# First tiles loaded and multiplied in halves, block by block, with the sum of exponents kept in PSUM

## The edit

- The own rows (tile 0) and tile 1 are loaded in halves from a tensor of their own, and the key weights in five loads instead of four, each contiguous in memory, in the order in which the blocks need them; ScalarE and VectorE split in that order.
- TensorE multiplies block by block: tile 0 and tile 1 take turns over the 8 blocks, where before half of tile 0, half of tile 1, the rest of tile 0 and the rest of tile 1 followed one another. 4 products of ones stand behind the own half instead of 12, and none within.
- Tile 0's remainder goes into another buffer, so that the own rows can be scaled and split for the queries out of the copy on chip; their second load is gone, and so is the queue's wait ahead of the tables. VectorE rounds them in place of ScalarE.
- The turned gate columns and the gate products leave the bank of the exponents (for columns of the key banks), and the exponents add up in that bank over the tiles: from tile 2 on four matmuls add what is missing for the tile before (its logs times ones less the table) and this tile's own later tokens onto what is there. VectorE's running sum (`gate_sum`) and the unsplit logs of tile 3 are gone.
- Loads: tile 2 comes ahead of `h` and the constants. ScalarE's list rounds tile 4 ahead of tile 1's gate logs.

```diff
-WHOLE_LOGS = (3,)
...
-KEY_LOADS = ((0, 2), (2, 4), (4, 6), (6, 8))
-
-KEYS_AHEAD = 4
-
-ONES_FIRST, ONES_BEHIND_OWN = 18, 12
-ONES_BEFORE = {2: 1}
+KEY_LOADS = ((0, 1), (1, 2), (2, 4), (4, 6), (6, 8))
+
+ONES_FIRST, ONES_BEHIND_OWN = 18, 4
...
-                return own_x[:, :], a0_hi[:, :], a0_lo[:, :]
+                return own_x[:, :], a0_hi[:, :], k2_lo[:, 0:2, :].rearrange("p a c -> p (a c)")
...
+        def turned_at(n):
+
+            return slice(KEY_A, KEY_A + P), n % 3
+
+        def gate_at(n):
+
+            return ps[:, GATE_BANK, 0:GK_COLS] if n == 0 else ps[:, 3 + n % 3, GK_COLS:2 * GK_COLS]
+
+        def parts_of(n):
+
+            return slice(n % 2 * GK_COLS, (n % 2 + 1) * GK_COLS)
...
-            sp.dma_start(own_x[:, :], xt_in[0, :, :]).then_inc(own_loaded, 16)
-            for i, (lo, hi) in enumerate(KEY_LOADS):
-                sp.dma_start(w_raw[:, lo * KEY_COLS:hi * KEY_COLS], wk_in[:, lo * KEY_COLS:hi * KEY_COLS]).then_inc(wk_loaded[i], 16)
-                if hi == KEYS_AHEAD:
-                    load_xt(1)
+            def load_keys(i):
+                lo, hi = KEY_LOADS[i]
+                cols = (hi - lo) * KEY_COLS
+                sp.dma_start(w_raw[:, lo * KEY_COLS:hi * KEY_COLS],
+                             wk_in[P * lo * KEY_COLS:P * hi * KEY_COLS].rearrange("(p c) -> p c", c=cols)).then_inc(wk_loaded[i], 16)
+
+            def load_half(n, i, loaded):
+                sp.dma_start(xt_slot(n)[0][:, HALVES[i]], first_in[n, i, :, :]).then_inc(loaded, 16)
+
+            load_half(0, 0, own_loaded)
+            load_keys(0)
+            load_half(1, 0, xt_loaded[0])
+            load_keys(1)
+            load_keys(2)
+            load_half(0, 1, own_half_loaded)
+            load_half(1, 1, second_half_loaded)
+            load_keys(3)
+            load_keys(4)
+            load_xt(2)
             sp.dma_start(h[:, :], x_in).then_inc(h_loaded, 16)
-            sp.dma_start(consts[:, :], consts_in[:, 0:C_TABLES]).then_inc(consts_loaded, 16)
+            sp.dma_start(consts[:, :], consts_in[:, 0:C_TABLES]).then_inc(h_loaded, 16)
             sp.dma_start(wg_raw[0:GATE_ROWS, :], wg_in).then_inc(wg_loaded, 16)
-            for n in range(2, XT_SLOTS + 1):
-                load_xt(n)
-                load_rows(n - 1)
+            load_rows(1)
+            load_xt(3)
+            load_rows(2)
             sp.dma_start(rope_t[:, :, :, :], rope_in).then_inc(rope_loaded, 16)
-            sp.wait_ge(k_done, 1)
-            sp.dma_start(own_x[:, :], xt_in[0, :, :]).then_inc(own_reloaded, 16)
             sp.dma_start(tables[:, 0:C_DM - C_TABLES], consts_in[:, C_TABLES:C_DM]).then_inc(tables_loaded, 16)
             load_rows(XT_SLOTS)
...
-            for i in range(2):
-                own_hi_of(i)
-            for i, (lo, hi) in enumerate(KEY_LOADS):
-                act.wait_ge(gains_loaded, 16)
-                act.wait_ge(wk_loaded[i], 16)
-                for kt in range(lo, hi):
-                    copy(key_part(w_hi, kt), key_part(w_raw, kt), gains[:, G_MIX + kt:G_MIX + kt + 1]).then_inc(wk_hi_ready, 1)
-                if hi == KEYS_AHEAD:
-                    halves_hi_of(1)
-            act.wait_ge(h_loaded, 16)
-            act.wait_ge(consts_loaded, 16)
+            own_hi_of(0)
+            key_hi_of(0)
+            half_hi_of(1, 0)
+            key_hi_of(1)
+            key_hi_of(2)
+            own_hi_of(1)
+            half_hi_of(1, 1)
+            key_hi_of(3)
+            key_hi_of(4)
+            half_hi_of(2, 0)
+            half_hi_of(2, 1)
+            act.wait_ge(h_loaded, 32)
...
-            for n in range(2):
-                if n:
-                    gate_ln(0)
-                glr_of(n)
-                halves_hi_of(n + 2)
-                row_norm(n + 1)
+            glr_of(0)
+            row_norm(1)
+            gate_ln(0)
+            glr_of(1)
+            half_hi_of(3, 0)
+            half_hi_of(3, 1)
+            xt_hi_of(4)
             gate_ln(1)
+            row_norm(2)
+            key_decay(1)
             glr_of(2)
-            scaled_hi()
-            key_decay(1)
-            xt_hi_of(4)
             row_norm(3)
             gate_ln(2)
+            glr_of(3)
             split_to(3)
             for n in range(3, TILES):
                 k2_hi_of(n - 2)
-                glr_of(n)
+                if n > 3:
+                    glr_of(n)
...
             def scale_own():
-                dve.wait_ge(own_reloaded, 16)
-                dve.wait_ge(k_done, 1)
+                dve.wait_ge(xt_lo_ready, 1)
                 blocks = own_x[:, :].rearrange("p (k t) -> p k t", k=KT)
                 V.tensor_tensor(blocks, blocks, gains[:, G_MIX:G_MIX + KT].unsqueeze(2).broadcast_to([P, KT, P]), ALU.mult)\
                     .then_inc(own_scaled, 1)
-            def scaled_lo():
-
+            def split_own():
+
+                dve.wait_ge(own_scaled, 1)
+                dve.wait_ge(k_done, 1)
+                V.tensor_copy(a0_hi[:, :], own_x[:, :]).then_inc(scaled_hi_ready, 1)
                 dve.wait_ge(scaled_hi_ready, 1)
                 V.tensor_tensor(a0_lo[:, :], own_x[:, :], a0_hi[:, :].bitcast(F32), ALU.subtract).then_inc(scaled_lo_ready, 1)
...
-            def gate_sum(n):
-
-                dve.wait_ge(la_ready, n + 1)
-                if n > 2:
-                    dve.wait_ge(la_sum_ready, n - 2)
-                if n - 1 in WHOLE_LOGS:
-                    dve.wait_ge(e_done, n - 1)
-                V.tensor_tensor(la[:, (n + 1) % 2, GK_COLS:2 * GK_COLS], la[:, n % 2, GK_COLS:2 * GK_COLS], la_of(n), ALU.add)\
-                    .then_inc(la_sum_ready, 1)
...
+            own_lo_of(0)
+            key_lo_of(0)
+            half_lo_of(1, 0)
+            key_lo_of(1)
+            key_lo_of(2)
+            own_lo_of(1)
+            half_lo_of(1, 1)
+            key_lo_of(3)
+            key_lo_of(4)
+            half_lo_of(2, 0)
+            half_lo_of(2, 1)
+            scale_own()
             gate_weights()
-            dve.wait_ge(consts_loaded, 16)
-            for n in range(3):
-                if n >= 1:
-                    glr_t_of(n - 1)
-                    halves_lo_of(n + 1)
-                if n == 2:
-                    scale_own()
-                if n >= 1:
-                    log_gate(n - 1)
-                if n == 1:
-                    decayed_keys(0)
-                if n == 2:
-                    dve.wait_ge(tables_loaded, 16)
-                    V.tensor_copy(later[:, 0:P], mixer_table(C_SUF, P))
-                    split_logs(1)
-                    dve.wait_ge(rope_loaded, 16)
-                    decayed_keys(1)
+            dve.wait_ge(h_loaded, 32)
+            glr_t_of(0)
+            decayed_keys(0)
+            split_own()
+            log_gate(0)
+            half_lo_of(3, 0)
+            glr_t_of(1)
+            half_lo_of(3, 1)
+            xt_lo_of(4)
+            log_gate(1)
+            dve.wait_ge(tables_loaded, 16)
+            V.tensor_copy(later[:, 0:P], mixer_table(C_SUF, P))
+            V.tensor_tensor(later[:, P:2 * P], ones[:, :], mixer_table(C_SUF, P), ALU.subtract)
+            split_logs(1)
+            dve.wait_ge(rope_loaded, 16)
+            decayed_keys(1)
             glr_t_of(2)
...
             def turn_glr(n):
                 pe.wait_ge(glr_ready, n + 1)
-
-                if n:
-                    pe.wait_ge(la_ready, n)
+                cols, bank = turned_at(n)
+                T.transpose(ps[0:GATE_ROWS, bank, cols], glr[:, n % 2, :, :].rearrange("p q c -> p (q c)"), ident)\
+                    .then_inc(glr_turned, 1)
+
+            def gates(n):
+                pe.wait_ge(glr_t_ready, n + 1)
+                T.matmul(gate_at(n), glr_t[0:GATE_ROWS, n % 2, :], wg[0:GATE_ROWS, :],
+                         start=True, stop=True).then_inc(z_done, 1)
+
+            def exponents(n):
+
+
+
+                dst = ps[:, GATE_BANK, 0:GK_COLS]
                 if n > 1:
                     pe.wait_ge(ee_ready, n - 1)
-                T.transpose(ps[0:GATE_ROWS, GATE_BANK, 0:P], glr[:, n % 2, :, :].rearrange("p q c -> p (q c)"), ident)\
-                    .then_inc(glr_turned, 1)
-
-            def gates(n):
-                pe.wait_ge(glr_t_ready, n + 1)
-                T.matmul(ps[:, GATE_BANK, 0:GK_COLS], glr_t[0:GATE_ROWS, n % 2, :], wg[0:GATE_ROWS, :],
-                         start=True, stop=True).then_inc(z_done, 1)
-
-            def exponents(n):
-
-                dst = ps[:, GATE_BANK, 0:GK_COLS]
-                if n in WHOLE_LOGS:
-                    pe.wait_ge(tables_loaded, 16)
-                    pe.wait_ge(la_ready, n + 1)
-                    pe.wait_ge(la_sum_ready, n - 2)
-                    T.matmul(dst, mixer_table(C_SUF, P), la_of(n), start=True, stop=False)
-                    T.matmul(dst, ones[:, :], la[:, n % 2, SUMS], start=False, stop=True).then_inc(e_done, 1)
-                    return
```

(223 more changed lines are left out.)

2 lines of the change are left out of this document (removed).

## The computation

```python
proj = rmsnorm(x, g) @ w_in            # q, k, v, g_lr, gate of GLA; q, k, v, gate of retention
log_a = log_sigmoid(g_lr @ w_gate + b_gate) / 16      # per token and key column, from a rank-16 product
bcum = cumsum(log_a, within chunks of 64 tokens)
contrib = einsum('jk,jv->kv', k * exp(b_last - bcum), v)   # a chunk's part of the state
state = exp(b_last) * state + contrib                      # carried over the chunks
...
h = h + cross_attention(rmsnorm(h), rmsnorm(mem)); h = h + squared_relu_mlp(rmsnorm(h)); rmsnorm(h)
```

## Where the time went without the edit

| | before |
|---|---|
| median of 3 runs | 337.8 us (337.73 to 338.53) |
| profiled execution, its own time | 338.46 us |
| its span (cores: 334.4 to 336.6) | 336.6 us |
| granted TensorE clock of the cores | 0.996 to 1.000 |
| PE busy | 328.2 us, 97% |
| DVE busy | 264.9 us, 79% |
| ACT busy | 233.9 us, 69% |
| DMA | 79.43 MB, mean 236 GB/s |

### Its profile

The page is one execution under the profiler, slowest core; times in us unless marked ns, Lnnn a source line. Parts: engine busy times, 40 slices in busy tenths (PEclk is TensorE's granted clock), DMA queues, the critical chain, the costliest instruction groups (busy, mean ns, idle before and its releaser), DMA issues.

```text
span 336.6 us, 4930 instructions; the slowest of 8 cores (334.4 to 336.6 us)
## 1 busy us (share of the span) xinstructions
PE 328.2 (97%) x1902; PEld 285.4 (85%) x1902; DVE 264.9 (79%) x329; ACT 233.9 (69%) x338; POOL 9.7 (3%) x11
## 2 busy tenths in 40 slices
PE   8999999999999999999999999999999999999993
PEld 7998999997788888899998888877788888888883
DVE  0658999998779874997898675977988997897754
ACT  2678988776478645647785495667689977797713
POOL 0000000000000018100000000000000000000000
PEclk9999999999999999999999999999999999999998
DMA  6999995249610020649799959939999999999401
GB/s 166 318 328 321 337 328 173 99 156 291 237 55 1 2 100 26 249 156 296 227 331 320 354 202 303 327 121 313 334 331 340 349 346 345 334 350 349 160 1 62
DMA packets 13383, 79.43 MB, mean 236 GB/s; under 512 B 1616, under 2 KB 2096, under 8 KB 5296
## 3 DMA queue, kind: packets, MB, share of 16 engines
q1 hardware_dynamic: 13072, 78.90, 69.6%
q10 hardware_dynamic: 288, 0.22, 0.2%
HBM read 78.59 MB, written 0.52 MB: 235 GB/s over the span
## 4 chain that ended last, share of the span: by engine, by line
PE 86%; DMA 4%; ACT 3%; DVE 2%; SPq 2%; issue 1%; DVEq 0%
PE ps L1549 26%; PE ps L1551 26%; PE ps L1550 25%; DMA xr_raw<-xr_in 4%; PE ps L1741 3%; PE ps L1773 2%; DVE w_parts L1073 1%; SPq L584 1%; ACT gate L756 1%; PE ps L1781 1%; PE ps L1803 1%; SPq L577 1%; PE ps L1619 0%; PE ps L1794 0%; SPq L587 0%
## 5 line engine op out<-in xcount | busy, mean ns | idle before, releaser
L647 ACT ACTIVATE w_parts<-w_raw 128x2048 fp32r<-128x2048 f32 x40 | 75.5, 1907 | 0.1
L1073 DVE TENSOR_TENSOR w_parts<-w_raw,w_parts 128x2048 fp32r<-128x2048 f32 x24 | 54.7, 2286 | 7.1 <-ACT w_parts L647 7.0
L1549 PE MATMUL ps<-w_parts,a_hi 128*128 128x512 f32 (+1 forms) x132 | 51.6, 391 | 0.4 <-DVE w_parts L1073 0.2
L1550 PE MATMUL ps<-w_parts,a_hi 128*128 128x512 f32 x120 | 46.8, 390 | 0.0
L647 ACT ACTIVATE w_hi<-w_raw 128x2048 fp32r<-128x2048 f32 x22 | 41.6, 1909 | 1.3 <-DMA w_raw<-w_in 1.3
L1550 PE MATMUL ps<-w_raw_lo,a_hi 128*128 128x512 f32 (+1 forms) x100 | 38.1, 381 | 0.0
L1549 PE MATMUL ps<-w_hi,a_hi 128*128 128x512 f32 x88 | 35.0, 398 | 0.2
L1073 DVE TENSOR_TENSOR w_raw_lo<-w_raw,w_parts 128x2048 fp32r<-128x2048 f32 x15 | 33.8, 2283 | 1.4 <-ACT w_parts L647 1.4
L1549 PE MATMUL ps<-w_parts,xt_hi 128*128 128x272 f32 x112 | 32.5, 290 | 0.0
L1551 PE MATMUL ps<-w_parts,xt_raw_lo 128*128 128x272 f32 x112 | 31.8, 284 | 0.0
L1550 PE MATMUL ps<-w_parts,xt_hi 128*128 128x272 f32 x112 | 31.8, 284 | 0.0
(11 more groups left out here) (240 smaller groups left out, 736.7 us busy)
## 6 DMA issues: line engine op xcount, KB each, us to landing
w_raw<-w_in SPq DMA_DIRECT2D x62, 1024.0 KB, 11.9
xt_raw<-xt_in SPq DMA_DIRECT2D x7, 512.0 KB, 8.1
xr_raw<-xr_in SPq DMA_DIRECT2D x7, 512.0 KB, 9.5
w_raw<-wk_in SPq DMA_DIRECT2D x4, 528.0 KB, 10.5
own_x<-xt_in SPq DMA_DIRECT2D x2, 512.0 KB, 6.7
mem_raw<-mem_in SPq DMA_DIRECT2D x1, 1024.0 KB, 5.1
h<-x_in SPq DMA_DIRECT2D x1, 512.0 KB, 12.7
gfin<-gfin_in SPq DMA_DIRECT2D x1, 512.0 KB, 22.4
```

Of the source, the lines that this page charges most:

```text
L647: return A.activation(dst, src, ACT.Copy, scale=scale)
L1073: V.tensor_tensor(lo_of(u), raw_of(u), hi_of(u).bitcast(F32), ALU.subtract).then_inc(w_lo_ready, 1)
L1549: T.matmul(dst, a_hi, b_hi, start=start, stop=False)
L1550: T.matmul(dst, a_hi, b_lo, start=False, stop=False)
```

## On the chip

Change in run time: +0.98%.

| | before | after |
|---|---|---|
| median | 338.37 us | 341.8 us |
| ratio | | 1.0098, 95% interval 1.0081 to 1.0115 |
| profiled execution, its own time | 338.46 us | 342.08 us |
| span of its slowest core (all cores) | 336.6 us (334.4 to 336.6) | 340.3 us (336.1 to 340.3) |
| PE busy on it | 328.2 us | 327.7 us |

The change makes the kernel slower by 1.0%, some 3.3 us. (One run of the changed kernel, in which a whole die ran at a lower clock to the end, is left out of the ratio.)

The account below looks back on a forecast made before the run. TensorE was taken as the bound where the change acts, with the loads ahead of it; -1.7 us at the start and +1.5 us at the exponents' wait gave net -0.2 us, so 337.6 us, range 336.0 to 339.3.

Parts of the forecast that it names:

- the start comes 1.5 to 1.9 us sooner: Start of TensorE: halved loads bring the first key product from 11.24 to near 9 us, first two tiles ending near 21.7 us.
- its own 1.6 us: Loads ahead of the first key product: 520 KB instead of 1,040 KB at about 320 GB/s saves some 1.6 us.
- tile 4 lands near 30.2 us: Tile 4's transfer lands near 30.2 us instead of 31.8 us, without the own rows' second load (512 KB, 1.6 us).
- a landing 1.5 us sooner would save the lead: Tile 4's load: if it lands 1.5 us sooner than worked out, the lead survives and the time is 336.2 us.
- a wait of 2.7 us on TensorE: Before tile 1's exponents: TensorE comes at about 31 us, they can start near 33.7 us, so it waits 2.7 us.
- lead and wait cancel: From the start to the first exponents: -1.7 us at the start, +1.5 us at the wait, net -0.2 us.
- a shift at 40 us passes to the end: Behind 50 us TensorE is full, so a shift at 40 us should reach the kernel's end unaltered.
- a way to the slower side: At the long wait: TensorE's granted clock, 1.00 before, drops and own queries wait for a later split; about 339.6 us.
- VectorE's saved sum of logs off the path: Summing exponents in PSUM frees VectorE of a 0.42 us sum per tile, taken not to shorten the path.

## Afterwards

### Why the prediction was wrong

**The main cause.** ScalarE's list rounds tile 4 ahead of tile 1's gate logs (and VectorE's list takes tile 4's remainder ahead of tile 1's log), and tile 4's transfer lands at 30.0 us on the slowest core, 3 us after the gate product (26.84 us) that the logs needed. TensorE waits up to 3.87 us for the exponents that follow (its sums of tile 1's logs), and five of the eight cores then run at the lower clock. With that order alone undone the changed kernel took 337.86 us instead of 341.8 us, 0.9985 of the kernel before. With that order alone put into the kernel before, it took 343.93 us instead of 338.35 us.

**Forecast: the start comes 1.5 to 1.9 us sooner, the first key product near 9 us. Right in kind, and too small.** It ran at 7.71 us on the slowest core. The medians of the cores are 8.21 us against 10.45 us, 2.2 us sooner, and tile 2's first product, behind both first tiles, came at 20.94 us against 23.07 us. The forecast went by the core whose first product came latest (11.24 us; the others had 9.23 to 10.87), and its own 1.6 us give 9.6 us and not 9.

**Forecast: tile 4 lands near 30.2 us, the exponents can start near 33.7 us. Right on the slowest core.** They were 30.0 and 33.91 us there. The load was issued at 20.87 us instead of 23.68 us and was under way for 9.11 us instead of 8.1 us. VectorE's remainder of tile 4 (1.22 us), which the forecast did not name, ran beside the log steps and ended with them, 32.31 against 32.23 us. On the other seven cores tile 4 landed at 28.2 to 29.5 us. That also answers the forecast that a landing 1.5 us sooner would save the lead: three cores had it at 28.2 to 28.3 us, and TensorE still waited 1.5 to 1.9 us on them.

**Forecast: a wait of 2.7 us on TensorE. Right in kind.** It was 3.87 us on the slowest core and 1.5 to 3.9 us over the cores, since tile 3's lower blocks ended at 30.0 us there and not at 31.

**Forecast: lead and wait cancel, -1.7 and +1.5 us, and a shift at 40 us passes to the end. This is the step that failed.** The measured sum was +3.3 us. The forecast's own figures did not give its sum either: with the exponents and four blocks of tile 3 done at 34.1 us, against 33.9 us before, the shift is +0.2 us and not -0.2. The rest has three reasons.

- *The lower clock was left out of the sum.* It was named as a way to the slower side, at 339.6 us, where the measured time was 341.8 us. It is part of the likely case: with the wait five of the eight cores fell to half the granted clock, 1.2 instead of 2.4 GHz. From the exponents to the next tile's gate product took 5.57 us on the slowest core (33.91 to 39.48 us) and 3.34 us on core 2 (33.30 to 36.64 us), whose clock stayed: 2.2 us for the same instructions. The Trainium skill, page "Perfetto Trace Analysis", section "Matmul Optimizations", says that TensorE's power follows its use and asks for matmuls back to back; the granted clock of these traces agrees, as it was 0.50 on the slowest core from 33 to 38 us, in and behind a wait of 3.87 us without a matmul. With the wait filled by products that feed nothing, the clock stayed at 1.00 on every core and the kernel took 340.57 us, 1.2 us less, though its exponents came 0.8 us later in the median. The rows of the slowest core (6), then those of core 2:

```profile
33.91 0.77 PE L1613 MATMUL ps<-la_parts,later 128*128 128x256 f32 x2 [3.87 <-DVE la_parts L1149]
39.48 0.28 PE L1599 MATMUL ps<-wg_raw_lo,glr_t 96*128 96x256 f32 x1
...
33.30 0.47 PE L1613 MATMUL ps<-la_parts,later 128*128 128x256 f32 x2 [3.19 <-DVE la_parts L1149]
36.64 0.28 PE L1599 MATMUL ps<-wg_raw_lo,glr_t 96*128 96x256 f32 x1
```

- *The time is that of the slowest of eight cores.* The forecast set the wait against one core of the kernel before, the one whose exponents came last (32.13 us): exponents 1.6 us later, with two more blocks of tile 3 done (1.5 us), came out as nothing. Over the cores the exponents started at 30.86 us before and at 32.95 us after (medians), 2.1 us later; on core 6 at 29.89 and 33.91 us, 4.0 us later. So core 6, the fastest before with 334.4 us, ended last with 340.3 us.
- *Behind it, the other engines' lists have no slack.* On all eight cores of the changed kernel TensorE waits again, 0.6 us at tile 3's exponents and 0.7 us for tile 5's remainder. No such wait was in the kernel before, where VectorE ended that remainder 0.4 us ahead of its use; now it is used 0.15 us after its end. The chain of waits on the slowest core, from ScalarE's rounding of the first query weights on, has VectorE's work in a row:

```profile
41.27 1.81 ACT w_parts L661
43.15 2.17 issue
45.32 0.29 DVE glr_t L1158
...
49.51 0.43 DVE la_parts L1149
49.94 1.15 DVE xt_raw_lo L1132
51.08 0.14 issue
51.22 0.36 PE ps L1549
```

The "issue" of 2.17 us is VectorE's split of those weights (43.11 to 45.40 us in its timeline); there is no gap up to tile 5's first product. Part of this is the change's own. The forecast put VectorE's saved sum of logs off the path; but tile 3's logs, unsplit before, are now split (0.29 and 0.43 us in place of the sum's 0.43), and they stand ahead of tile 5's remainder. From VectorE's split of the first query weights to the end of that remainder it is 7.96 us on every core (within 0.01 us), 7.63 us before. VectorE's rows of the slowest core before and after:

```profile
39.18 2.29 DVE L1073 TENSOR_TENSOR w_parts<-w_raw,w_parts 128x2048 fp32r<-128x2048 f32 x1 [0.25 <-ACT w_parts L647]
45.25 0.43 DVE L1145 TENSOR_TENSOR la<-la 128x256 f32<-128x256 f32 x1
45.59 1.22 DVE L1105 TENSOR_TENSOR xt_raw_lo<-xt_raw,xt_hi 128x1024 fp32r<-128x1024 f32 x1
...
43.11 2.29 DVE L1091 TENSOR_TENSOR w_parts<-w_raw,w_parts 128x2048 fp32r<-128x2048 f32 x1 [0.78 <-ACT w_parts L661]
49.18 0.29 DVE L1148 CAST la_parts<-la 128x256 fp32r<-128x256 f32 x1
49.51 0.43 DVE L1149 TENSOR_TENSOR la_parts<-la,la_parts 128x256 fp32r<-128x256 f32 x1
49.85 1.22 DVE L1132 TENSOR_TENSOR xt_raw_lo<-xt_raw,xt_hi 128x1024 fp32r<-128x1024 f32 x1
```

On core 6 the three add up: 4.0 us at the exponents less 1.5 us for the two more blocks, 2.2 us for the clock, and 1.4 us between the next gate product and tile 5's keys, which began at 51.22 us instead of 45.00 us.

**Where the lead of the start went.** Even with tile 4 rounded behind tile 1's logs again, a first key product sooner by 2.7 us in the median (7.75 against 10.45 us) ends as no difference at tile 5 (46.18 against 46.03 us). Tile 1's gate product ran at 27.41 us against 27.56 us, since it now stands behind all eight blocks of tile 2 and not behind six (two blocks are 1.5 us), and on two of the cores TensorE also waited 0.9 and 1.0 us for gate columns that ScalarE made late, behind waits of 1.5 us for the constants and 1.1 to 1.3 us for rows. The first exponents ran at 30.67 against 30.86 us, with four blocks of tile 3 done ahead of them instead of two. The 1.5 us of work that this is ahead comes back as waits: 0.5 us for tile 4's remainder, 0.4 us for logs and 0.7 us for tile 5's remainder, the same on all eight cores. Moving tile 1's gate product ahead of one more block gained nothing that could be measured (0.9981 of the kernel before), because the exponents then still stood behind the blocks and ScalarE waited 0.43 us for them. From the decay that ScalarE takes of these exponents to tile 5's keys it is 15.0 us on every core of both kernels, so exponents earlier in TensorE's order could free those 0.43 us; that was not tried. Before the change the same distance was 14.6 us, with VectorE's remainder done 0.4 us ahead of its use.

**Not separated.** What the sum in PSUM, the halves and the dropped second load bring one by one was not run; together, with tile 4 rounded behind tile 1's logs, they are worth between nothing and 0.3% (0.9985 of the kernel before, interval 0.9966 to 1.0003). ScalarE's rounding and VectorE's remainder of tile 4 were moved together each time; as they ended within 0.1 us of each other, what either alone would cost is not shown.

### What to carry to other kernels

In a fixed list, an operation that waits for a transfer holds back all that stands behind it: before moving one up, compare its landing with the moment when its successor could have run. Then count such a wait twice on TensorE, once as idle time and once as the clock behind it, and over all cores rather than on the one that the profile shows. A lead in one engine is lost where the next one has no slack: follow it to the first place where the other engines' lists have no gap.

### What the runs showed of the hardware

The length of one wait does not tell whether the clock falls. In one execution of the changed kernel core 0 fell to 0.50 behind a wait of 1.9 us, while core 2 stayed at 1.00 behind 3.2 us; in the kernel before with the order moved, core 0 stayed at 1.00 behind 3.5 us, and core 3 fell to 0.50 behind 3.4 us. The stretches of 30 to 35 and 35 to 40 us on cores 2 and 0 of the changed kernel, and on core 0 its wait and one single microsecond:

```profile
core 2: us, PE busy (x) PEld busy (x) DVE busy (x) ACT busy (x) POOL busy (x), PEclk, DMA share, GB/s
30.00:35.00 5.00, 1.81 (x15) 1.73 (x15) 4.39 (x12) 4.78 (x13) 0.00 (x0) 1.00 0.99 331
35.00:40.00 5.00, 5.00 (x44) 5.00 (x43) 1.92 (x6) 4.40 (x11) 0.00 (x0) 1.00 0.92 324
...
core 0: us, PE busy (x) PEld busy (x) DVE busy (x) ACT busy (x) POOL busy (x), PEclk, DMA share, GB/s
30.00:35.00 5.00, 3.08 (x19) 2.92 (x18) 4.03 (x13) 4.74 (x14) 0.00 (x0) 0.82 1.01 342
35.00:40.00 5.00, 5.00 (x37) 5.00 (x36) 1.56 (x5) 2.95 (x7) 0.00 (x0) 0.84 0.83 266
...
32.11 0.47 PE L1613 MATMUL ps<-la_parts,later 128*128 128x256 f32 x2 [1.92 <-DVE la_parts L1149]
...
34.00:35.00 1.00, 1.00 (x6) 1.00 (x6) 0.16 (x2) 0.90 (x5) 0.00 (x0) 0.50 1.04 365
```
